# The feed-forward down projections by seven products per pair of row blocks, with x added to in place

**Profile.** One profiled execution on the slowest core, in us unless ns is written; L12 is line 12 of the kernel. 1 busy time (PEld: TensorE's weight loads), 2 busy tenths in 40 slices (PEclk: granted clock), 3 DMA queues, 4 the chain that ended last, 5 costly groups with the idle time before them and its releaser, 6 DMA issues.

```text
span 3113.7 us, 44099 instructions; the slowest of 8 cores (3085.7 to 3113.7 us)
## 1 busy us (share of the span) xinstructions
PE 3053.7 (98%) x15196; PEld 1428.5 (46%) x15196; DVE 1699.4 (55%) x2404; ACT 1123.9 (36%) x1565; POOL 185.1 (6%) x300
## 2 busy tenths in 40 slices
PE   7999999999999999999999999999999999999998
PEld 3544454444444445444444445444444444544443
DVE  3122467666465347666556345766655624676652
ACT  3121352434243145143424225433433414524431
POOL 0000000100000000000000000010000000001000
PEclk8889999999999999999999999999999999999999
DMA  9667542525756644424665573343567463422354
GB/s 179 97 134 120 83 80 43 149 50 87 120 118 99 99 71 79 120 43 82 102 137 90 86 117 69 55 122 55 91 101 139 85 109 62 89 75 55 68 91 108
DMA packets 51235, 292.47 MB, mean 94 GB/s; under 512 B 5568, under 2 KB 5712, under 8 KB 25808
## 3 DMA queue, kind: packets, MB, share of 16 engines
q0 software_dynamic: 38944, 249.33, 46.6%
q1 hardware_dynamic: 12080, 40.30, 3.8%
HBM read 495.94 MB, written 22.02 MB: 166 GB/s over the span
## 4 chain that ended last, share of the span: by engine, by line
PE 93%; DVE 3%; DMA 2%; issue 1%; ACT 0%; DVEq 0%; SPq 0%; ACTq 0%; POOLq 0%
PE psum_all L496 92%; DMA sb_sloth<-ffn_w 1%; PE psum_all L507 1%; DVE sb_hT L1168 1%; DMA sb_slot<-xa_wo 1%; DVE sb_hT L1165 0%; DMA sb_sloth<-w_in 0%; DVE sb_xT L1523 0%; DMA ov_xin<-x 0%; DVE ov_gated L1173 0%; DVE ov_ga_hi L1484 0%; DVE ov_pwA L1452 0%; ACT ov_rstd L894 0%; DVE ov_pwB L1457 0%; DVE ov_dfT L1461 0%
## 5 line engine op out<-in xcount | busy, mean ns | idle before, releaser
L496 PE MATMUL psum_all<-sb_hT,sb_sloth 128*128 128x512 f16 (+1 forms) x5984 | 1358.2, 384 | 22.6 <-DMA sb_sloth<-ffn_w 11.1
L496 PEld LDWEIGHTS psum_all<-sb_hT,sb_sloth 128*128 128x128 f16 (+1 forms) x5984 | 585.1, 99 | 729.6 <-issue 107.5
L496 PE MATMUL psum_all<-ov_gated,sb_slot 128*128 128x512 bf16 x2816 | 611.4, 379 | 0.0
L496 PEld LDWEIGHTS psum_all<-ov_gated,sb_slot 128*128 128x128 bf16 x2816 | 275.6, 98 | 332.2
L878 ACT ACTIVATE ov_sq<-sb_xT 128x2048 bf16<-128x2048 f32 x64 | 122.2, 1909 | 712.8 <-DVE sb_xT L1282 407.2
L496 PE MATMUL psum_all<-ov_T,sb_sloth 128*128 128x512 f16 x1512 | 346.9, 379 | 5.3 <-DVE sb_hT L1204 5.2
L1223 DVE TENSOR_TENSOR ov_scratch<-psum_all,ov_scratch 128x1024 f32<-128x1024 f32 x126 | 154.3, 1225 | 215.4 <-PE psum_all L496 215.2
L496 PEld LDWEIGHTS psum_all<-ov_T,sb_sloth 128*128 128x128 f16 x1512 | 147.2, 98 | 185.8 <-issue 22.8
L1173 DVE TENSOR_TENSOR ov_gated<-psum_all,ov_sl 128x512 bf16<-128x512 f32 x163 | 110.8, 687 | 192.9 <-PE psum_all L496 174.4
L901 ACT ACTIVATE ov_sl<-psum_all 128x512 bf16<-128x512 f32 x163 | 96.2, 590 | 225.1 <-PE psum_all L496 224.9
L918 ACT ACTIVATE ov_scratch<-psum_all 128x1024 f32<-128x1024 f32 x126 | 129.0, 1024 | 127.2 <-PE psum_all L496 127.2
(11 more groups left out here) (164 smaller groups left out, 2897.1 us busy)
## 6 DMA issues: line engine op xcount, KB each, us to landing
sb_sloth<-ffn_w POOLq DMA_DIRECT2D x88, 1024.0 KB, 9.6
sb_slot<-ffn_w POOLq DMA_DIRECT2D x88, 704.0 KB, 11.6
sb_sloth<-w_in POOLq DMA_DIRECT2D x44, 1024.0 KB, 11.2
ov_xin<-x SPq DMA_DIRECT2D x14, 1024.0 KB, 19.9
out<-sb_xT SPq DMA_DIRECT2D x14, 1024.0 KB, 9.3
sb_slot<-w_up_a POOLq DMA_DIRECT2D x8, 1024.0 KB, 9.3
sb_slot<-w_mix_out POOLq DMA_DIRECT2D x8, 1024.0 KB, 9.4
sb_slot<-kq_s POOLq DMA_DIRECT2D x8, 1024.0 KB, 8.7
```

What stands on the lines that cost most here:

```text
L496: ins = pe.matmul(o, a, r, start=first, stop=last, skip_group_check=adds)
```

**Timings so far.**

| What | Value |
|---|---|
| median of 3 runs (lowest to highest) | 3178.87 us (3095.03 to 3501.99) |
| the profiled execution, its slowest core (span) | 3113.7 us |
| spans of the 8 cores in it | 3085.7 to 3113.7 us |
| mean granted TensorE clock of the cores | 0.986 to 0.996 |
| TensorE (PE) busy | 3053.7 us, 98% |
| VectorE (DVE) busy | 1699.4 us, 55% |
| ScalarE (ACT) busy | 1123.9 us, 36% |
| a down weight block, from issue to landing | 11.6 us (median of 88) |
| one addition of a down result to x | 0.69 us (128 of them) |

**Reference program.**

```python
x = x + 0.5 * swiglu(rmsnorm(x, ffn1_norm), ffn1_w1, ffn1_w3, ffn1_w2)
x = x + hybrid_mixer(rmsnorm(x, mix_norm), ...)       # gated linear attention, pooling, merge
x = x + cross_attention(rmsnorm(x, xa_norm), rmsnorm(mem, mem_norm), ...)
x = x + 0.5 * swiglu(rmsnorm(x, ffn2_norm), ffn2_w1, ffn2_w3, ffn2_w2)
return rmsnorm(x, final_norm)

def swiglu(h, w1, w3, w2):
    return (silu(h @ w1) * (h @ w3)) @ w2    # h @ w1, h @ w3: "up"; @ w2: "down"
```

**Patch.** A down projection is taken as a 2x2 block product: the halves of the contraction are the even and the odd blocks of `gated`, the halves of the output are row blocks i and i + 4, the halves of the tokens are the two chunks. For each i of 0 to 3 there are seven products of 11 matmuls, in place of four groups of 22. VectorE forms four sums of weights for each i (1408 elements per partition each) and four sums of tokens per tile and layer (11 blocks of 512 each): two of these over the whole width beside the up projection's pairs 5 to 9, parts of the third there too, the rest behind the last pair and in the first row pair. The products are added to x from PSUM by seven updates for each i, or nine in the last row pair where the plan `FIRST_CHUNK_EARLY` holds. `gated` becomes float16. x has two buffers, one for each parity of t, and is loaded into its own place; each down weight block is loaded once per tile and layer, where three were loaded twice. Squares for the next norm are formed per row pair in the down projection; the final norm of a tile is scaled in the next tile's up projection. Four projection groups that read a chunk normed just ahead of them go abreast, block by block of the contraction (`kc_abreast`). The core of the diff:

```diff
+A, B, C, D_, E_ = range(5)
+DOWN_BANKS = [(6, 7, 2, 3, 5), (0, 1, 4, 5, 7)]
+NORM_BANK = 3
+STEADY = [(1, A, True, [(0, 0)]), (2, B, True, [(0, 0)]), (6, A, False, [(0, 1)]), (5, C, True, [(1, 1)]),
+          (7, A, False, [(1, 1)]), (3, C, False, [(0, 1)]), (4, A, False, [(1, 0)])]
+FIRST_CHUNK_EARLY = [(1, A, True, [(0, 0)]), (2, B, True, [(0, 0)]), (6, A, False, [(0, 1)]), (4, D_, True, [(1, 0)]),
+                     (7, A, False, [(1, 0), (1, 1)]), (5, C, True, [(1, 1), (0, 1)]), (3, E_, True, [(0, 1)])]
+SUMS_EARLY = [(5, C, True, [(1, 1)]), (1, A, True, [(0, 0)]), (4, D_, True, [(1, 0)]), (6, A, False, [(0, 1)]),
+              (2, B, True, [(0, 0)]), (7, A, False, [(1, 0), (1, 1)]), (3, C, False, [(0, 1)])]
+QUARTER = {1: (0, 0), 2: (0, 1), 6: (0, 2), 7: (1, 0), 4: (1, 1), 3: (1, 2)}
+
+def down_plan(t, layer, i):
+
+    if i < 3:
+        return STEADY
+    return SUMS_EARLY if layer == 1 and t + 1 < NT else FIRST_CHUNK_EARLY
...
-    xT = sb("xT", [128, 8, T], F32)
+    xbuf = [sb(f"xbuf{i}", [128, 2, 8, SUB], F32) for i in range(2)]
...
+    T1d = [over(f"T1d{i}", xbuf[i], 16, [128, 11, SUB], F16) for i in range(2)]
+    T2dx = [over(f"T2dx{i}", xbuf[i], 27, [128, 5, SUB], F16) for i in range(2)]
+    T2dm = over("T2dm", memT, 0, [128, 6, SUB], F16)
...
+    def w2_quarter(t, l, i, n):
+        if n == 5:
+            e, off = SLOT.get(("s2", t, l, i), (0, 0))
+            return slots_h[e][:, off:off + W2Q].rearrange("p (a b) -> p a b", b=128)
+        half, q = QUARTER[n]
+        return slots_h[SLOT.get(("w2", t, l, i + 4 * half), 0)][:, q * W2Q:(q + 1) * W2Q].rearrange("p (a b) -> p a b", b=128)
+
+    def b_block(t, n, k):
+
+        if n in (1, 7):
+            return gated[:, 2 * k, sl(0 if n == 1 else 1)]
+        if n in (2, 3):
+            return gated[:, 2 * k + 1, sl(0 if n == 2 else 1)]
+        if n == 5:
+            return T1d[1 - t % 2][:, k, :]
+        if n == 6:
+            return T2dx[1 - t % 2][:, k, :] if k < 5 else T2dm[:, k - 5, :]
+        return hT[:, k, sl(1)] if k < 8 else T4[:, k - 8, :]
...
+            a0, b0, a1, b1, e = home
+            for i, (a, b) in enumerate([(a0, b0), (a1, b1), (a0, b0), (a1, b1)]):
+                if i >= 2:
+                    pool.wait_ge(S["w2sum"], at("w2sum", t, l, i - 2, 4))
+                if i == 1:
+                    SUM_AFTER[("s2", t, l, 0)] = last_reader[a1]
+                    SLOT[("s2", t, l, 0)] = (a1, 2 * W2Q)
+                load(("w2", t, l, i), w2_d[l][i], ("dn", t, l, i, last_of(t, l, i, (1, 2, 6))), a)
+                load(("w2", t, l, i + 4), w2_d[l][i + 4], ("dn", t, l, i, last_of(t, l, i, (7, 4, 3))), b)
+                if i > 0:
+                    SUM_AFTER[("s2", t, l, i)] = last_reader[e]
+                    SLOT[("s2", t, l, i)] = (e, 0)
+                    last_reader[e] = ("dn", t, l, i, 5)
+            pool.wait_ge(S["w2sum"], at("w2sum", t, l, 3, 4))
+            order[:] = [a0, b0, e, a1, b1] if down_plan(t, l, 3) is SUMS_EARLY else [a0, b0, a1, e, b1]
...
-            norms = down_norms(t, l)
-            for s, m in down_order():
-                wv = v3(weights("w2", t, l, m, s), NJ, 128)
-                early, late = (max(at("gated", t, l, j, s_) for j in js for s_ in (0, 1) if s_ <= s)
-                               for js in (range(NJ - 2), range(NJ)))
-                pe.wait_ge(S["gated"], early)
-                b = ring()
-                group(("down", t, l, m, s), b, ("x", f"d{l}", t, m, s),
-                      [(banks[b], wv[:, j, :], gated[:, j, sl(s)], j == 0, j == NJ - 1) for j in range(NJ)],
-                      late={NJ - 2: ("gated", late)})
-                for what, kind_, t_, c_ in norms.get((s, m), []):
-                    if what == "rest":
-                        ones(kind_, t_, c_)
+            down(t, l)
+
+        def down(t, l):
+            for i in range(4):
+                for n, bank, fresh, _ in down_plan(t, l, i):
+                    b = DOWN_BANKS[i % 2][bank]
+                    key = ("dn", t, l, i, n)
+                    late = {}
+                    if i == 0 and n == 1:
+                        pe.wait_ge(S["gated"], at("gated", t, l, NJ - 3, 0))
+                        pe.wait_ge(S["gated"], at("gated", t, l, NJ - 3, 1))
+                        late = {10: [("gated", at("gated", t, l, NJ - 2, 0))]}
+                    if i == 0 and n == 2:
+                        late = {10: [("gated", at("gated", t, l, NJ - 1, s)) for s in range(2)]}
+                    if n in (1, 2):
+                        weights("w2", t, l, i)
+                    elif n == 4:
+                        weights("w2", t, l, i + 4)
+                        pe.wait_ge(S["dsum"], at("dsum", t, l, 4, 11))
+                    else:
+                        pe.wait_ge(S["w2sum"], at("w2sum", t, l, i, {5: 1, 7: 2, 6: 3, 3: 4}[n]))
+                        if n != 3:
+                            pe.wait_ge(S["dsum"], at("dsum", t, l, {5: 1, 7: 3, 6: 2}[n], 11))
+                    wv = w2_quarter(t, l, i, n)
+                    group(key, b, ("x", "update", t, l, i, n),
+                          [(banks[b], wv[:, k, :], b_block(t, n, k), fresh and k == 0, k == 10) for k in range(11)],
+                          adds=not fresh, late=late)
+                    if i == 3 and n == 5 and down_plan(t, l, 3) is FIRST_CHUNK_EARLY:
+                        ones("mix" if l == 0 else "fin", t, 0, NORM_BANK)
...
+                    kc_abreast([("q", t, m, 0) for m in range(4)], [("q", t, m, 0) for m in range(4)],
+                            lambda m, kc: (wq_[:, kc, m * 128:(m + 1) * 128], hT[:, kc, sl(0)]), 8, ("mix", t, 0))
+                    ones("mix", t, 1)
...
+        def w2_sums(t, l, i):
+            v = {n: w2_quarter(t, l, i, n) for n in range(1, 8)}
+            for half in range(2):
+                a = SLOT.get(("w2", t, l, i + 4 * half), 0)
+                dve.wait_ge(S[f"slot{a}"], at(f"slot{a}", "w2", t, l, i + 4 * half))
+            if SUM_AFTER.get(("s2", t, l, i)) is not None:
+                dve.wait_ge(S["mm"], at("mm", *SUM_AFTER[("s2", t, l, i)]))
+            if i == 1:
+                dve.wait_ge(S["mm"], at("mm", "dn", t, l, 0, 5))
+            dve.tensor_tensor(out=v[5], in0=v[7], in1=v[4], op=ALU.add).then_inc(S["w2sum"], tick("w2sum", t, l, i, 1))
+            dve.tensor_tensor(out=v[7], in0=v[1], in1=v[7], op=ALU.subtract).then_inc(S["w2sum"], tick("w2sum", t, l, i, 2))
+            dve.wait_ge(S["w2sum"], at("w2sum", t, l, i, 1))
+            dve.tensor_tensor(out=v[6], in0=v[5], in1=v[1], op=ALU.subtract).then_inc(S["w2sum"], tick("w2sum", t, l, i, 3))
+            dve.wait_ge(S["w2sum"], at("w2sum", t, l, i, 3))
+            dve.tensor_tensor(out=v[3], in0=v[2], in1=v[6], op=ALU.subtract).then_inc(S["w2sum"], tick("w2sum", t, l, i, 4))
+
+        gv = gated[:].rearrange("p (k a) n -> p k a n", a=2)
+
+        def token_sums(t, l, lo, hi):
+
+            b11, b12, b22 = gv[:, lo:hi, 0, sl(0)], gv[:, lo:hi, 0, sl(1)], gv[:, lo:hi, 1, sl(1)]
+            first = T1d[1 - t % 2][:, lo:hi, :]
+            for j in (2 * hi - 2, 2 * hi - 1):
+                for s in range(2):
+                    dve.wait_ge(S["gated"], at("gated", t, l, j, s))
+            dve.tensor_tensor(out=first, in0=b12, in1=b11, op=ALU.subtract).then_inc(S["dsum"], tick("dsum", t, l, 1, hi))
+            dve.tensor_tensor(out=b12, in0=b22, in1=b12, op=ALU.subtract).then_inc(S["dsum"], tick("dsum", t, l, 3, hi))
+            if lo < 5:
+                top = min(hi, 5)
+                dve.wait_ge(S["dsum"], at("dsum", t, l, 1, hi))
+                dve.tensor_tensor(out=T2dx[1 - t % 2][:, lo:top, :], in0=gv[:, lo:top, 1, sl(1)], in1=T1d[1 - t % 2][:, lo:top, :],
+                                  op=ALU.subtract).then_inc(S["dsum"], tick("dsum", t, l, 2, top))
+
+        def token_sums_2(t, l):
+            dve.wait_ge(S["mm"], at("mm", "up", t, l, NJ - 1, 1, 3) if (t, l) == (0, 0) else at("mm", "w", t, l, NP - 1, 4, 3))
+            dve.wait_ge(S["dsum"], at("dsum", t, l, 1, 11))
+            dve.tensor_tensor(out=T2dm[:], in0=gv[:, 5:11, 1, sl(1)], in1=T1d[1 - t % 2][:, 5:11, :],
+                              op=ALU.subtract).then_inc(S["dsum"], tick("dsum", t, l, 2, 11))
+
+        def token_sums_4(t, l):
+            for j in (NJ - 2, NJ - 1):
+                dve.wait_ge(S["gated"], at("gated", t, l, j, 0))
+            dve.wait_ge(S["dsum"], at("dsum", t, l, 2, 11))
+            dve.tensor_tensor(out=hT[:, 0:5, sl(1)], in0=gv[:, 0:5, 1, sl(0)], in1=T2dx[1 - t % 2][:],
+                              op=ALU.subtract).then_inc(S["dsum"], tick("dsum", t, l, 4, 5))
+            dve.tensor_tensor(out=hT[:, 5:8, sl(1)], in0=gv[:, 5:8, 1, sl(0)], in1=T2dm[:, 0:3, :],
+                              op=ALU.subtract).then_inc(S["dsum"], tick("dsum", t, l, 4, 8))
+            dve.tensor_tensor(out=T4[:, 0:3, :], in0=gv[:, 8:11, 1, sl(0)], in1=T2dm[:, 3:6, :],
```

(141 more changed lines are left out.)

312 lines of the change are left out of this document (171 added, 141 removed), and 2 rows, old and new, of the table SIGNALS.

**After the run.** The kernel now needs 1.5% more time.

| What | Before | After |
|---|---|---|
| times that are compared | 3095.03 us | 3140.95 to 3144.57 us, three runs |
| ratio of these times | | 1.0151 (95%: 1.0121 to 1.018) |
| span of the profiled execution | 3113.7 us | 3142.6 us |
| TensorE busy, slowest core | 3053.7 us, 15196 matmuls | 3010.8 us, 14860 matmuls |
| VectorE busy | 1699.4 us | 1973.0 us |

The other runs (3178.87 to 3714.91 us before, 3389.41 after) fell in disturbed executions and are left out of every comparison here. The change made the kernel slower. Part of the ratio comes from how the cores start. The windows of 40 to 160 us of the kernel before on two cores of one die show both kinds, first core 0, then core 3.

A forecast was written before the change was run, and what follows sets the result against it. TensorE was taken to bound the kernel, with 93% of the chain of waits. 76 us saved less 52 us (seam 30, norms 12, end 5, VectorE queues 5) gave a gain of 24 us, near 3080 us, range 3035 to 3150.

The forecast's parts named there:

- The saving: Down projections: seven products for eight remove 352 of 2816 matmuls at 0.217 us each, 76.4 us, all on the path.
- The wait at the seam: Start of each down projection: third product waits for weight sums, gates, token sums and first update; about 4 us each, 30 us.
- The sum: Whole kernel: 76 us saved less 52 us of costs, a gain of 24 us on 3095 to 3114 us.
- the load on the up projection: Up pairs: fuller VectorE queues cost about 5 us; most added VectorE work is hidden there.
- The new work: VectorE: four weight sums per row pair, about 0.9 us each, some 28 token-sum blocks, at least twelve 0.69 us updates per down.
- The norm behind the last row pair: Five downs: first chunk's norm starts one product before the end, with 2.4 us of cover; 2 to 3 us each, 12 us.
- the end: End of the kernel: both chunks are scaled behind the last product, 5 us more.
- The rival named: Later row pairs wait for weight sums: 4 us at 24 row pairs, 3175 us; slower by over 2% had chance 0.09.

The follow-up runs named there:

- one further edit: The changed kernel with the first feed-forward's second-chunk norm reading the first chunk's x in tiles 1 to 3; ratio 1.0039 to the kernel before.

**Why the prediction was wrong.**

Forecast was 24 us faster, 3080 us; 3140.95 to 3144.57 us were timed. Some cores start slowly, at 0.81 of the clock until about 200 us, in either kernel; between cores of the same kind the change came out 21 to 27 us slower. The main cause is that TensorE stands where it did not stand before, and that its clock falls to half behind these waits. Between the slowest cores of the two profiled executions the span grew by 28.9 us: the 336 matmuls fewer save 73 us, but TensorE stands 72 us more (60 to 132), and the matmuls that are left take 30 us longer. The largest single place is the seam, where the down projection starts while VectorE still forms the last `gated` blocks and the sums. With the order of the first seven products alone changed, so that the seam has work to cover it, the time falls by 33 us on one chip (3112.8 to 3079.2 and 3131.0 to 3097.5, with one further edit in both). The median core without the slow start gained 29 us, of which about 20 are waiting and 10 are clock. With that order as the only edit the kernel took 3091.44 us in one run, where the kernel before took 3092.9 to 3096.9 on the same chip.

1. **The saving was right.** Forecast were 76.4 us for 352 matmuls. The down projections have exactly 352 fewer; the sums for the norms have 16 more (212 for 196), so 336 are missing, 73 us at 0.217 us each.
2. **The wait at the seam was right in mechanism and size.** Forecast was that the third product waits about 4 us for the weight sums, the gates (the VectorE instructions that write `gated`), the second token sum and the first update, 30 us in all. Measured: 25.1 us in 8 waits (2.7 us in most, 6.0 in the first) and 5.4 us more at matmuls that wait for a gate (8.7 for 3.3), 30.5 us. The third product began 8.3 us behind the first down matmul in tile 1, where 8.7 were worked out.
3. **The step that failed: a wait was priced at its own length.** The sum took 52 us for waits and nothing for the clock behind them. In tile 1 TensorE did one matmul between 788 and 790 us, at the seam, and the windows behind it show its clock at 0.50, its level of 1.2 GHz, until about 795 us. In the windows of 20 us from 220 us to 60 us before the end, no core of the kernel before lost any clock; of the changed kernel each lost 24 to 35 us, standing time counted too, and on its slowest core the matmuls took 30 us longer than their number explains. This term alone is larger than the 24 us of gain that were forecast. A wait of 3 us put into seven seams of the kernel before, with nothing else changed, cost 28 us for 20 to 21 us of waiting, and its windows show 0.50 too. The lower clock thus comes from the waits, not from the new products. The Trainium skill, "TensorE: Matmul & The Clock Gate", Part 1, gives TensorE a clock of 1.2 GHz when cold and 2.4 GHz when warm; the windows at the waits agree, 0.50 and 1.00, with other values where a window holds a switch. The slow start does not fit these two: on core 0 of the kernel before every window of 1 us from 50 to 80 us reads 0.81.
4. **The second step that failed: the load on the up projection was priced at 5 us.** There the waits ahead of the ones matmuls (matmuls with a matrix of ones, which add up the squares of a norm) of the next tile's second chunk are 11.3 us on one core and 20.2 on another, 15.3 in the mean of eight, 4.1 to 4.7 us stand at the first chunk's squares, and the tile sums of the up projection's seven products cost 10.1 us where they had 5.2: about 20 to 29 us more. Two parts were overlooked. x's second chunk now lands in the place of the token sums, is issued only near the end of the down projection (847.76 us) and lands about 22 us later; when that norm read the first chunk's x instead, which gives wrong results but takes the load away, the wait was 10.0 us on every core. These 10 us are the norms' own queue on ScalarE and VectorE: the squares of that norm, and the final norm of the former tile that VectorE scales ahead of their sum. The kernel before did this norm's squares during the down projection. The new work was also counted low: four token sums of 11 blocks are 44 per down projection, not some 28, and VectorE's busy time rose by 273.6 us.
5. **The norm behind the last row pair was about right, the end too dear.** Forecast were 12 us for five downs; measured were 6.7 us at the projection groups that go abreast in the four tiles and 3.9 us at other matmuls behind a norm. The end was put at 5 us and came to 1.6, with 2.4 us of waiting at its last ones matmuls where 2.1 had been: from the end of the last down matmul to the end of the span it took 15.4 us before (3098.3 to 3113.7) and 17.0 us after (3125.6 to 3142.6).
6. **The rival named, a wait for weights in every later row pair, did not come.** The blocks landed in 6.5 us, against 11.6 before, and TensorE shows no wait for them in a row pair after the first. VectorE's weight sums took 0.88 us for 1408 elements, as estimated. The Trainium skill, "VectorE: DVE Perf Modes", the tier table, gives tensor_tensor twice the rate on bf16 operands in SBUF that it has on fp32 ones; the rows agree and show it for float16: 0.69 us for 1024 float16 elements, and as much for 512 where one operand is float32 (the gates).

**What to carry to other kernels.**

A wait of TensorE in an otherwise full kernel costs more than it lasts: here 3 us of standing were followed, in some of the cases, by about 3 us at half clock, so taking away 20 us of waiting at eight seams was worth 29 us on the median core. It was worth 33 us in the time, which the slowest core sets, as the drops do not hit all cores alike. When a scheme trades matmuls for sums on another engine, look at the seam where the last input arrives: order the products so that those whose operands exist come first, and put the ones that need a chain of sums and updates behind them. And when a tile gives up its own place, ask when its next load can now be issued, and what norm waits for it.

**What the runs showed of the hardware that was not expected.**

The granted clock fell behind waits as short as 3.0 to 3.4 us, to 0.50 for some 3 us, but not each time: in the kernel before with 3 us of waiting added at seven places it fell behind three of them on one core, and the loss was 5.2 to 12.0 us a core. What picks them was not tried. Between 45 and 200 us some cores ran at about 0.81 while fully busy (545 matmuls in 120 us) and others at 1.00 (650), in the same program and execution and on the same die; it is worth some 23 us of the span (3112.1 against 3089.1 us), as much as the change itself, and it has to be taken out before two kernels are compared. What causes it was not tried.
